# Prompt attentions in rounds of three and four chunks, with a ring of 128-column places for the probabilities

## The diff under test

Rounds hold three or four chunks in the sparse stage (3, 3, 3 or 4, 3, 3 for a half pair in place of 2, 2, 2, 2, 1 or five times 2) and three and two in the dilated one (in place of 2, 2, 1). AHEAD stays 4 rounds. The unit buffers become one tile of 60 (sparse) or 44 (dilated) places of 128 columns for two heads; a branch's row takes consecutive places and wraps to place 0 where it wouldn't fit. The mask of a piece waits for the transposes of the last chunk that held its places, in place of the last chunk of the unit 6 or 8 before. There are 8 or 6 buffers for transposed chunks instead of 4, and 8 or 12 sets of the small per-unit tiles. Preparations of the next pair's q and k, and their loads, are spread over the new rounds. The ring of PSUM banks stays at 7.

```diff
--- before.py
+++ after.py
@@ -1276,9 +1276,11 @@
     sparse = kind == "sparse"
     NBR = 3 if sparse else 1
     NC = 2 * NBR
-    UB = 6 if sparse else 8
+    UB = 8 if sparse else 12
     AHEAD = 4
-    N_T = 4
+    N_T = 8 if sparse else 6
+    ROUNDS = {9: (3, 3, 3), 10: (4, 3, 3)} if sparse else {5: (3, 2)}
+    SLOTS = 60 if sparse else 44
     N_COEF = UB if sparse else 16
     RING = 7
     SEL, WIN, CMP = 0, 1, 2
@@ -1286,19 +1288,21 @@
     units = []
     chunks = []
     steps = []
-    rows = [0, 0]
+    next_slot = 0
     for i in range(n_pairs):
         for half in range(2):
             slots = []
             for at in range(4 * half, 4 * half + 4):
                 t, u = PROMPT_ORDER[at], len(units)
-                segs = [(CMP, 0, None)] if sparse else []
-                for br, blocks in ((SEL, range(t + 1)), (WIN, range(max(0, t - 4), t + 1)))[0:2 if sparse else 1]:
-                    segs.append((br, P * sum(1 if x[2] is None else len(x[2]) for x in segs), list(blocks)))
-                for br, s0, blocks in segs:
-                    for m in range(1 if blocks is None else len(blocks)):
-                        slots.append((u, br, s0 + m * P, s0, blocks))
-                rows[u % 2] = max(rows[u % 2], slots[-1][2] + P)
+                segs = []
+                for br, blocks in ((CMP, None), (SEL, list(range(t + 1))), (WIN, list(range(max(0, t - 4), t + 1))))[0 if sparse else 1:3 if sparse else 2]:
+                    n = 1 if blocks is None else len(blocks)
+                    if next_slot + n > SLOTS:
+                        next_slot = 0
+                    segs.append((br, next_slot * P, blocks))
+                    for m in range(n):
+                        slots.append((u, br, (next_slot + m) * P, next_slot * P, blocks))
+                    next_slot += n
                 units.append((i, t, at, segs))
             first = len(chunks)
             for c0 in range(0, len(slots), 4):
@@ -1310,13 +1314,28 @@
                     else:
                         pieces.append((u, br, a, a + w, s0, blocks, x * P))
                 chunks.append((i, len(slots[c0:c0 + 4]) * P, pieces))
-            for c in range(first, len(chunks), 2):
-                steps.append(list(range(c, min(c + 2, len(chunks)))))
+            for n in ROUNDS[len(chunks) - first]:
+                steps.append(list(range(first, first + n)))
+                first += n
     n_chunks, n_steps = len(chunks), len(steps) + AHEAD + 2
     pair_first = [next(c for c in range(n_chunks) if chunks[c][0] == i) for i in range(n_pairs)] + [n_chunks]
     first_chunk = [min(c for c in range(n_chunks) if any(x[0] == u for x in chunks[c][2])) for u in range(len(units))]
     last_chunk = [max(c for c in range(n_chunks) if any(x[0] == u for x in chunks[c][2])) for u in range(len(units))]
     step_of = {c: k for k, now in enumerate(steps) for c in now}
+
+    held_by, follows, fresh = {}, {}, []
+    starts = {}
+    for c, (i, width, pieces) in enumerate(chunks):
+        for u, br, a, b, s0, blocks, o in pieces:
+            starts.setdefault(u, (c, o))
+            before = [held_by[x] for x in range(a // P, (b + P - 1) // P) if x in held_by]
+            follows[c, o] = max(before, default=None)
+            assert not before or step_of[max(before)] + AHEAD <= step_of[c]
+            if blocks is None and not before:
+                fresh.append(s0)
+        for u, br, a, b, s0, blocks, o in pieces:
+            for x in range(a // P, (b + P - 1) // P):
+                held_by[x] = c
 
     masked_of, n_masked, emptied_at = {}, 0, {}
     for c, (i, width, pieces) in enumerate(chunks):
@@ -1343,7 +1362,7 @@
         k = step_of[last_chunk[u]]
         exps[k + 1].append(u)
         assert step_of[first_chunk[u]] + AHEAD >= k + 3
-        assert u < UB or step_of[last_chunk[u - UB]] + AHEAD <= step_of[first_chunk[u]]
+        assert u < UB or last_chunk[u - UB] <= max(f for (c, o), f in follows.items() if f is not None and (c, o) <= starts[u])
         if u % 4 == 3:
             sums[k + AHEAD + 1].append(u // 4)
             outs[k + AHEAD + 1].append(u // 4)
@@ -1351,7 +1370,7 @@
     for i in range(1, n_pairs):
         k0, k1 = step_of[pair_first[i - 1]], step_of[pair_first[i]]
         for n, (what, x) in enumerate(q_units):
-            preps[k0 + (k1 - k0) * (n + 1) // (len(q_units) + 1)].append(("prep", (what, i, x)))
+            preps[k0 + 1 + (k1 - k0 - 1) * n // len(q_units)].append(("prep", (what, i, x)))
     if sparse:
         k0, k1 = step_of[pair_first[1]], step_of[pair_first[3]]
         for n, x in enumerate(itertools.product(range(2), range(2))):
@@ -1404,7 +1423,7 @@
             con, con_in = outer.pair.con, outer.pair.con_in
             q_in = [outer.pair.q_in, sb("q_in1", [P, NT, P])]
         qT = [sb(f"qT{b}", [P, T]) for b in range(2)]
-        pr = [sb(f"pr{b}", [P, 2, rows[b % 2]]) for b in range(UB)]
+        pr = sb("pr", [P, 2, SLOTS * P])
         prT = [sb(f"prT{b}", [P, 512]) for b in range(N_T)]
         warm = sb("warm", [P, 1])
         nmax = [sb(f"nmax{b}", [P, NC]) for b in range(UB)]
@@ -1540,9 +1559,10 @@
                     for to, fr in stores:
                         sp.dma_start(to, fr).then_inc(rows_stored, 16)
                 for g in range(len(units) // 4):
-                    if g % 2 == 0 and g // 2 + 2 < n_pairs:
-                        sp.wait_ge(turned, turned_after("prep", (q_units[-1][0], g // 2, q_units[-1][1])))
-                        load_pair(sp, g // 2 + 2)
+                    i = (g + 1) // 2
+                    if (g == 0 or g % 2 == 1) and i + 2 < n_pairs:
+                        sp.wait_ge(turned, turned_after("prep", (q_units[-1][0], i, q_units[-1][1])))
+                        load_pair(sp, i + 2)
                     if next_loads is not None:
                         if g < EVEN_RING:
                             next_loads.load_unit(sp, g)
@@ -1623,7 +1643,7 @@
                     for u, br, a, b, s0, blocks, o in chunks[c][2]:
                         pe.wait_ge(scaled if sparse else probs, scaled_count(u, br, e))
                         for at in range(a, b, P):
-                            last = nc.tensor.transpose(to[:, o + at - a:o + at - a + P], pr[u % UB][:, e, at:at + P], con("ident"))
+                            last = nc.tensor.transpose(to[:, o + at - a:o + at - a + P], pr[:, e, at:at + P], con("ident"))
                     last.then_inc(turned, 1)
 
                 def times_v(c):
@@ -1635,7 +1655,7 @@
                     g = i // 4
                     for x, (u, br, a, b, s0, blocks, o) in enumerate(pieces):
                         t, at, segs = units[u][1:4]
-                        if at % 4 == 0 and a == 0 and u >= 4:
+                        if at % 4 == 0 and br == segs[0][0] and a == s0 and u >= 4:
                             pe.wait_ge(acc_taken, u // 4)
                         cols = slice((at % 4) * P, (at % 4 + 1) * P)
                         for k in range(a, b, P):
@@ -1648,7 +1668,8 @@
                                 else:
                                     lhs = v_sb[i % 2][:, blocks[(k - s0) // P], e * HD:(e + 1) * HD]
                                 ins = nc.tensor.matmul(ps_o[e * HD:(e + 1) * HD, cols], lhs, rhs,
-                                                       start=k == 0, stop=k + P >= end_of(segs, segs[-1][0]))
+                                                       start=br == segs[0][0] and k == s0,
+                                                       stop=br == segs[-1][0] and k + P >= end_of(segs, br))
                                 if x == len(pieces) - 1 and k + P >= b:
                                     ins.then_inc(used[e], 1)
 
@@ -1684,7 +1705,7 @@
                         w = NCB if blocks is None else P * len(blocks)
                         for e in range(2):
                             act.wait_ge(masked, masked_of[u, br, s0 + w, e])
-                            row = pr[u % UB][:, e, s0:s0 + w]
+                            row = pr[:, e, s0:s0 + w]
                             nc.scalar.activation(row, row, ACT.Exp, scale=-1.0, bias=nmax[u % UB][:, e * NBR + br:e * NBR + br + 1],
                                                  accum_out=lsum[u % UB][:, e * NBR + br:e * NBR + br + 1]).then_inc(probs, 1)
 
@@ -1721,8 +1742,8 @@
                 def mask_chunk(c):
                     for x, (u, br, a, b, s0, blocks, o) in enumerate(chunks[c][2]):
                         t, segs = units[u][1], units[u][3]
-                        if u >= UB and a == 0:
-                            dve.wait_ge(turned, turned_after("turn", (last_chunk[u - UB], 1)))
+                        if follows[c, o] is not None:
+                            dve.wait_ge(turned, turned_after("turn", (follows[c, o], 1)))
                         if br == SEL:
                             bias = con("selbias" if sparse else "abias")[:, (NT - 1 - t) * P + a - s0:(NT - 1 - t) * P + b - s0]
```

(6 more changed lines are left out.)

## What the kernel has to compute

```python
Q_BLOCK, HEAD_DIM, SEL_TOPK, SEL_BLOCK, C_WINDOW = 128, 64, 16, 64, 512
# with SEQ = 1024 there are 16 selection blocks, so the top 16 are all of them: "selected" is causal attention

def masked_softmax(s, mask):
    s = jnp.where(mask, s, NEG_INF)
    m = jnp.max(s, axis=-1, keepdims=True)
    p = jnp.where(mask, jnp.exp(s - m), 0.0)
    l = jnp.sum(p, axis=-1, keepdims=True)
    return p / jnp.where(l > 0, l, 1.0), ...

# one branch, one block of 128 queries:
s = jnp.einsum('nqgrd,nkgd->ngrqk', qb, kb) * HEAD_DIM ** -0.5
p, lse = masked_softmax(s, mask)
o = jnp.einsum('ngrqk,nkgd->nqgrd', p, vb)
# sparse layer: the three branches are summed with sigmoid gates
o = gates[:, :, :, 0] * o_cmp + gates[:, :, :, 1] * o_sel + gates[:, :, :, 2] * o_win
```

## Where the time went without the edit

| | |
|---|---|
| time, median of 3 runs | 1949.97 us |
| span of the profiled execution | 1942.0 us |
| TensorE (PE) busy | 1868.5 us, 96% |
| VectorE (DVE) busy | 865.3 us, 45% |
| ScalarE (ACT) busy | 698.2 us, 36% |
| GpSimd (POOL) busy | 389.0 us, 20% |
| transposes of probabilities, sparse (L1626) | 1184, 149.4 us busy, 278 ns mean |
| products with V, sparse (L1650) | 2112, 140.4 us busy, 276 ns mean |
| scores, sparse (L1617, without the compressed ones) | 928, 146.6 us busy, 430 ns mean |
| transposes of probabilities, dilated (L1626) | first start 359.1, last 468.0 us |
| first score, sparse; last run of products starts | 1363.0; 1817.15 us |
| dilated stage, 400 to 440 us | PE 39.74, DVE 33.04, ACT 25.47 us busy |

### Its profile

How to read it: one execution, slowest core, us unless ns; L and a number is a source line. 1 busy time by engine, 2 the same in 40 slices (tenths; PEclk the granted TensorE clock), 3 DMA queues, 4 the chain that set the end, 5 groups by cost and what they waited for, 6 DMA issues and landing times. The chain is left out here.

```text
span 1942.0 us, 35227 instructions
## 1 busy us (share of the span) xinstructions
PE 1868.5 (96%) x13566; PEld 1444.6 (74%) x13566; DVE 865.3 (45%) x2578; ACT 698.2 (36%) x1529; POOL 389.0 (20%) x552
## 2 busy tenths in 40 slices
PE   7999999998998999999999999999899999999898
PEld 6777777676866988788885555555688778788787
DVE  5222221686555352223312121212777777777534
ACT  5100000664433041000012323322667776776522
POOL 0000000002750000000032212100455555555200
PEclk9999999998998999999989999999999999999999
DMA  5443443654788563644264234160400000000464
GB/s 210 162 141 133 152 145 111 222 169 131 257 274 281 181 236 108 233 156 151 71 227 141 87 114 138 55 165 1 126 23 24 12 19 24 23 11 9 168 201 140
DMA packets 158532, 254.06 MB, mean 131 GB/s; under 512 B 33858, under 2 KB 109824, under 8 KB 154016
## 3 DMA queue, kind: packets, MB, share of 16 engines
q1 hardware_dynamic: 143904, 205.99, 32.8%
q0 software_dynamic: 4608, 33.56, 4.8%
q10 hardware_dynamic: 9856, 12.26, 2.1%
HBM read 205.85 MB, written 52.96 MB: 133 GB/s over the span
## 5 line engine op out<-in xcount | busy, mean ns | idle before, releaser
L1797 POOL TENSOR_SCALAR sparse_pr<-sparse_pr,sparse_coef,sparse_gate 128x63 f32<-128x63 f32 (+8 forms) x384 | 245.9, 658 | 208.2 <-DVE sparse_coef L1749 208.2
L1115 PE MATMUL x_acc<-x_w_hi,x_y_lo 128*128 128x478 f32 (+3 forms) x768 | 274.5, 357 | 2.3 <-DVE x_y_lo L963 2.2
L1115 PE MATMUL x_acc<-x_w_lo,x_y_hi 128*128 128x478 f32 (+3 forms) x768 | 268.9, 350 | 0.0
L1115 PE MATMUL x_acc<-x_w_hi,x_y_hi 128*128 128x478 f32 (+3 forms) x768 | 268.4, 349 | 0.0
L2950 PE MATMUL ss_ps_h<-ss_xT,cmp_w 128*128 128x508 f32 x512 | 244.0, 594 | 0.8 <-ACT ss_xT L2791 0.8
L1688 ACT ACTIVATE sparse_pr<-sparse_pr,sparse_nmax 128x63 f32<-128x63 f32 (+8 forms) x384 | 227.4, 597 | 2.9 <-DVE sparse_nmax L1743 2.9
L489 PE MATMUL h_acc<-h_w_hi,h_y_lo 128*128 128x512 f32 x448 | 177.3, 396 | 0.8 <-DVE h_y_lo L414 0.8
L489 PE MATMUL h_acc<-h_w_hi,h_y_hi 128*128 128x512 f32 x448 | 174.7, 390 | 0.0
L489 PE MATMUL h_acc<-h_w_lo,h_y_hi 128*128 128x512 f32 x448 | 174.6, 390 | 0.0
L1115 PEld LDWEIGHTS x_acc<-x_w_hi,x_y_lo 128*128 128x128 f32 x768 | 145.5, 189 | 29.1 <-issue 14.7
L1115 PEld LDWEIGHTS x_acc<-x_w_hi,x_y_hi 128*128 128x128 f32 x768 | 145.3, 189 | 11.3
(11 more groups left out here) (387 smaller groups left out, 2652.4 us busy)
## 6 DMA issues: line engine op xcount, KB each, us to landing
h<-cmp_w SPq DMA_DIRECT2D x56, 256.0 KB, 2.1
h_w_side<-in_even_w_in SPq DMA_DIRECT2D x16, 896.0 KB, 5.0
h_w_raw<-in_even_w_in SPq DMA_DIRECT2D x6, 2048.0 KB, 8.0
x_w_side<-in_odd_w_in SPq DMA_DIRECT2D x16, 716.0 KB, 4.8
cmp_lent<-in_odd_w_in SPq DMA_DIRECT2D x5, 1912.0 KB, 9.6
h<-x_out SPq DMA_DIRECT2D x40, 239.0 KB, 2.3
ev_unit<-in_cache_a_k SPq DMA_DIRECT2D x4, 2048.0 KB, 8.2
ev_unit<-in_cache_a_v SPq DMA_DIRECT2D x4, 2048.0 KB, 11.6
```

What stands on the lines that cost most here:

```text
L1115: last = nc.tensor.matmul(acc[b][:, 0:passes[p][3]], left[:, k, t * P:(t + 1) * P], weights(right, p)[:, k, :], start=(k == 0 and a == 0), ...
L1797: nc.gpsimd.tensor_scalar(row, row, one, gate[:, t, 2 * i + e, (br + 1) % 3:(br + 1) % 3 + 1], ALU.mult, ALU.mult).then_inc(scaled, 1)
```

## Measured

The kernel now needs 1.1% less time.

The changed kernel takes 1926.63 us (median) against 1949.93 us, a ratio of 0.9887 with a 95% interval of 0.987 to 0.9904: 22 us faster. The kernel before is not one sharp number: over 19 further runs it took 1944.06 to 1950.85 us. Its profiled execution was one of 1944.18 us, the profiled one of the changed kernel took 1926.79 us, so the two traces differ by 17.4 us (spans 1942.0 and 1924.6). One of the four runs of the changed kernel was a slow one (2347.4 us, at a mean granted clock of 0.747); it counts in the median, which without it would be 1926.47 us, and not in the ratio.

What follows compares the result with a forecast made beforehand. TensorE was taken to set the pace where the change acts, with VectorE setting it while the pipeline fills. The sum 1950 - 13 - 3 + 4 + 2 + 1 = 1941 us was shaded to 1942.5 us, range 1934 to 1950.

Steps and rivals of the forecast that it cites:

- the mechanism: Sparse stage, TensorE busy 49.80 of 50 us: time can only come from switches between kinds of work and pipeline filling and emptying.
- the seam: TensorE's switch into transposes, scores or products: 0.14, about 0.09 and about 0.2 us too much, about 0.4 us a round.
- the filling: Scoring before the first transpose: 13 chunks for 8 (sparse), 10 for 7 (dilated), costing 4 + 2 + 1 us.
- The forecast gain of 13 and 3 us: Fewer rounds at 0.4 us each: sparse 80 to 48 gains 13 us, dilated 24 to 16 gains 3 us.
- the prediction's rule: Chunks scored before the first transpose: each costs VectorE 1.4 us and TensorE some 0.7; 5 chunks add about 4 us.
- The waits put at nothing: Larger ring and extra buffers for transposed probabilities: they remove waits that are hardly there; no gain in the sum.
- The strongest way to the other side: Seven PSUM banks too few: TensorE waits about 0.5 us for masks in 48 sparse rounds, 1956 us; slower overall 0.13.
- The dilated stage: Rounds from 24 to 16 gain 3 us; 3 more chunks scored before the first transpose add about 2 us.
- The starting point: Whole kernel before the change: the sum starts from 1950 us.

## Looking back

### Why the prediction missed: the mechanism was right, the seam was sized too small and the filling had the wrong sign

The main cause is that TensorE changes its kind of work (transposes of probabilities, scores, products with V) less often: 94 changes fewer in the sparse stage and 24 fewer in the dilated one, at 0.17 us each, which is about 20 of the 23 us. With nothing but the rounds put back to two chunks, and the ring of places and every extra buffer kept, the kernel took 1949.5 us, 1.0008 times the kernel before. With the rounds of three and four kept and 183 more changes of kind put into the sparse stage, it took 1962.25 us, and the stage grew from 444.9 to 475.8 us, 0.17 us a change. In mid-stage the same 608 matmuls of one pair of heads take 53.14 us with 18 changes and 55.13 us with 30, TensorE waiting in neither.

The forecast was 1942.5 us (1934 to 1950); measured were 1926.63 us.

- Which way, and through what. The prediction said that a TensorE that counts as busy for 49.80 of 50 us still loses time at the seams between transposes, scores and products, and that there would be fewer of them. That holds: 240 to 146 in the sparse stage, 76 to 52 in the dilated one.
- The price of a seam. It put 0.4 us on a round's three seams, by the late start of the first instruction behind each: 0.14, 0.09 and 0.2. By the starts in the trace the first is 0.10, 0.09 and 0.10 us late, and the second another 0.06, 0.10 and 0.05, 0.50 us in all. That step missed the second instruction, and two of its readings were too high, which hid part of the miss. For 0.14 it took products as 0.05 us apart, where they start in pairs 0.11 apart. For 0.2 it took a merged row of scores as 384 columns wide to its end, where the last two pairs of it are 128 wide. That the size came out near is in part luck. The forecast gain of 13 and 3 us becomes 16 (94 x 0.17) and 4 us (24 x 0.17).
- The filling, the step that failed. It charged 4 + 2 + 1 = 7 us because 13 chunks (dilated: 10) instead of 8 (7) are scored before the first transposes while VectorE sets the pace. But with fewer chunks TensorE was not working in all of that time either: its first transposes then waited for GpSimd (0.95 us in the kernel before, 2.2 us in the run with rounds of two), because the first probabilities weren't scaled yet. In the first 50.3 us of the sparse stage, up to 1407.8 us, TensorE started 118 transposes, 136 scores and 140 products in the kernel before, and 106, 168 and 134 in the changed one. Priced at the pace of mid-stage (0.11 us for a transpose or a pair of products, 0.42 us for a pair of scores of 512 columns, less for narrower ones) that is about 34 and 36 us of work, so the filling gave some 2 us, 0.9 of it from five seams fewer, and cost nothing. Rounds of two with six of them ahead instead of four, thus 12 chunks, took 1943.66 against 1949.5 us, 5.8 us less where the prediction's rule gives a loss of 3 to 4. About 2 us of it is in the filling by the same count.
- The waits put at nothing. The prediction said that the larger ring and the buffers remove waits that are hardly there. There was one, and it is not the buffers that remove it: once a pair of heads, TensorE waited for VectorE's copy of the accumulators. In the kernel before:

```profile
1631.92 0.33 PE L1626 MATMUL sparse_ps<-constants_shared,sparse_pr 128*128 128x128 f32 x1
1632.45 0.63 PE L1582 MATMUL sparse_ps<-constants_shared,sparse_oT 128*128 128x128 f32 x4 [0.20 <-DVE sparse_oT L1758]
```

  The profile shows 0.20 us, but the two starts are about 0.52 us apart where the pace is 0.11: 0.41 us lost, eight times in the stage, 3.3 us. In the run with rounds of two and all buffers the waits are still there (seven in mid-stage, 3.6 us by the starts); with six rounds ahead, and with the rounds of three and four, they are gone in mid-stage.
- What was given back lies at the other end, the emptying, for which the sum had no term. In the last rounds TensorE stopped for 2.35 us. The timeline of the changed kernel shows why:

```profile
1778.21 3.28 PE L1646 MATMUL sparse_ps<-constants_shared,sparse_pr 128*128 128x128 f32 x28
...
1782.52 0.71 ACT L1709 ACTIVATE sparse_pr<-sparse_pr,sparse_nmax 128x512 f32<-128x512 f32 x1
...
1783.22 2.00 ACT L1533 COPY sparse_prT<-sparse_ps 128x512 f32<-128x512 f32 x4
1783.84 0.66 PE L1646 MATMUL sparse_ps<-constants_shared,sparse_pr 128*128 128x128 f32 x4 [2.35 <-ACT sparse_prT L1533]
```

  A round of four chunks has eight transposed banks and the ring has seven. The eighth waits for the first to be copied, and ScalarE is still at exponentials until 1783.22. The 44 products behind it then take 3.64 us where 44 take 2.57 in mid-stage, the stretch around them (1780 to 1790 us) having a mean clock of 0.83 of full speed. Together that is some 3.5 us.
- The strongest way to the other side, TensorE waiting 0.5 us a round for masks because of seven banks, did not happen: from 1402 to 1776 us the profile of the changed kernel shows no wait of TensorE at all. The shortage of banks shows once, at the end, and for transposes and not for scores. (The 1956 us given for this rival doesn't come out of the prediction's own terms: 48 x 0.5 = 24 us on top of 1941 is 1965.)
- The sparse stage adds up, as an estimate: 16 from seams, 3.3 from the waits for the accumulators, some 1.5 from the rest of the filling, less 3.5 at the emptying, is about 17; the traces show 17.5 us.
- The dilated stage was netted to 1 us. It is worth more: with its rounds alone put back to two the kernel took 1931.13 us, 4.5 us more. Seams account for 4 us of that; what its filling cost or gave was not separated, as the granted clock at the start of the stage differs from trace to trace (0.83 in the changed kernel, 0.77 in that run, 1.00 in the kernel before, from 345 to 355 us).
- The starting point. The sum began at 1950 us, which fits the timed runs. The kernel before took 1944.06 to 1950.85 us in other runs, and its trace is one of 1944.18 us, so that the first pair of traces shows only 17.4 of the 23 us between the medians. With the run that has the rounds of two and all buffers, traced at 1949.47 us, the account closes: the changed kernel is 4.9 us ahead of it when the sparse stage begins, gains 18.7 us in the stage and loses 0.8 behind it.

### What to carry to other kernels

Count the changes of TensorE's shape (rows by columns of the array, printed in the rows as 128*128, 64*128, 128*64) in a loop that is bound by TensorE, and price them by starts, not by busy time: compare matmuls per 50 us. Where a loop alternates transposes and two kinds of matmul, longer runs of each are worth buffers, as the buffers alone are worth nothing. Before charging a deeper pipeline for its longer filling, look at what the bound engine does in that time now. Price a repeated wait of TensorE by the starts too: the profile showed 0.2 us where 0.41 us were lost.

### What the runs showed of the hardware that I had not expected

- A seam delays two instructions. Into transposes 0.10 and 0.06 us, into scores 0.09 and 0.10, into products 0.10 and 0.05, nearly the same each time, at a granted clock of 1.00 (2.4 GHz). At 0.17 us a change they cost what a transpose and a half does.
- The delay goes with the change of shape, not with a change of source: in the run with seams added, four transposes of q (1609.42) are followed by twenty of probabilities (1609.91), 0.49 us apart. That is 0.17 for the second, three times 0.11, and no delay where the source changes. Nor does it need another destination: transposes and scores go to the same ring of PSUM banks, and the delay between them is there.
- Matmuls that share the array in halves start 6 or 7 ns apart and the next pair 0.11 us after the first (the two heads of a product: 28 in 1.70 us, 0.05 on average), so the pace has to be read over pairs.
- The Trainium skill, page "Perfetto Trace Analysis", section "Tensor Engine Instruction (MATMUL, LD_WEIGHTS)", says that the profiler estimates the end of a matmul and does not observe it. The trace agrees: the mean of one is 276 ns for products that start 0.05 us apart, and "50.00 us busy" stands for 521 matmuls as for 582.
